# Emptying the TensorE blocks one step later in an order that all engines share, raw q and k copied out and scaled in place, and the sub-keys in one load

## The diff under test

The walk takes the names of the parts, and each engine registers only the parts it has. TensorE's block and its emptying are now separate parts (`qk`/`qk_out` and so on), the emptying one step after the block; merge, out and the scores get one, one and two steps more, and the streams' attention two. The square of a raw q or k block is taken as before, but ScalarE also copies the block out, times its gain, and VectorE multiplies the copy by the root in place, three steps later. In the streams' attention the transposes come one step later, with four buffers for the probabilities. VectorE's and ScalarE's parts inside an attention step change their order. The eight sub-keys come in one 1 MB load into the space of u, and not in 128 KB with each query block.

```diff
 def emptied_by_act(b):
-    return V <= b < MERGE or (MERGE <= b < OUT and b % 2 == 0) or b >= PQ
+    return QK <= b < MERGE or (MERGE <= b < OUT and b % 2 == 0) or b >= PQ
...
+ATTEND_STEPS = (19, 19, 20)
...
         for j in range(DT):
-            glu(g, j)
+            do("glu", g, j)
+            if j >= 1:
+                do("glu_out", g, j - 1)
             pay(COST_GLU[g])
-        for i in range(8):
-            diags(g, i)
-            qk(g, i)
-            pay(COST_QK[g] / 2)
-            conv(g, i)
-            pay(COST_QK[g] / 2)
-        for i in range(4):
-            values(g, i)
-            if i == 0:
-                diags(g, DT)
-            pay(COST_V[g])
-        for s in range(18 + (g != LIVE)):
-            attend(g, s)
+        for s in range(12):
+            if s >= 4:
+                do("heads", g, s - 4)
+            if 3 <= s < 11:
+                do("roots", g, s - 3)
+            if s < 8:
+                do("qk", g, s)
+            else:
+                do("values", g, s - 8)
+            if s == 0:
+                do("glu_out", g, DT - 1)
+            elif s < 9:
+                do("qk_out", g, s - 1)
+            else:
+                do("values_out", g, s - 9)
+            if s < 8:
+                do("diags", g, s)
+                pay(COST_QK[g] / 2)
+                do("conv", g, s)
+            elif s == 8:
+                do("conv_end", g)
+            if 2 <= s < 10:
+                do("sums", g, s - 2)
+            pay(COST_QK[g] / 2 if s < 8 else COST_V[g])
+        do("values_out", g, 3)
+        for s in range(ATTEND_STEPS[g]):
+            do("attend", g, s)
             pay(COST_ATTEND[g])
...
-        for j in range(DT):
-            merge(g, j)
+        for j in range(DT + 1):
+            if j < DT:
+                do("merge", g, j)
+            if j >= 1:
+                do("merge_out", g, j - 1)
             pay(COST_MERGE[g])
-        for i in range(4):
-            out(g, i)
+        for i in range(5):
+            if i < 4:
+                do("out", g, i)
+            if i >= 1:
+                do("out_out", g, i - 1)
             pay(COST_OUT[g])
-        rows(g)
+        do("rows", g)
         pay(6)
-        for h in range(PH + 1):
+        for h in range(PH + 3):
+            if h >= 3:
+                do("scores_out", g, h - 3)
+                weave.scored = PH * FIRST_TILE[g] + (h - 2 if h < PH + 2 else PH * NT[g])
             if h < PH:
-                query(g, h)
-            if h >= 1:
-                scores(g, h - 1)
-                weave.scored = PH * FIRST_TILE[g] + (h if h < PH else PH * NT[g])
+                do("query", g, h)
+            if 1 <= h < PH + 1:
+                do("query_out", g, h - 1)
+            if 2 <= h < PH + 2:
+                do("scores", g, h - 2)
             pay(COST_OUT[g])
...
-            if b >= PQ:
-                h = b - PQ
-                if h >= 2:
-                    sp.wait_ge(aux_ps, AUX * g + RZ + h - 1)
-                elif g >= 1:
-                    sp.wait_ge(aux_ps, AUX * g - 1 + h)
-                sp.dma_start(keys[h % 2], keys_d[h]).then_inc(w_landed[slot], 16)
...
+            if n is not None and n % BLOCKS == PQ + 2:
+                sp.dma_start(u_r[:, 0:2048], keys_d).then_inc(keys_in, 16)
             load(at)
...
             square(SQUARES * g + 8 + i, bank(n)[:, 0:2 * T], 2 * T)
...
+            nc.scalar.activation(dst, bank(n)[:, 0:2 * T].rearrange("p (h t) -> p h t", h=2), ACT.Copy, scale=col(C_GQ + i // 4)).then_inc(blk_act, 1)
...
-                last = nc.vector.scalar_tensor_tensor(dst, bank(n)[:, part * T:(part + 1) * T], col(C_GQ + i // 4), r[:, part * T:(part + 1) * T],
-                                                      ALU.mult, ALU.mult)
...
+            nc.vector.tensor_tensor(dst, dst, r, ALU.mult).then_inc(head_ready, 1)
...
-            if 1 <= k <= 16:
-                turn(k - 1)
-            if k >= 2:
-                weighted(k - 2)
+            if 2 <= k < 18:
+                turn(k - 2)
+            if 3 <= k < 19:
+                weighted(k - 3)
```

More of the change, by code:

```diff
@@ L99, in landed_count @@
 def landed_count(at):
-    return 16 * sum(2 if block_at(k) is not None and block_at(k) % BLOCKS >= PQ else 1 for k in range(at % W_RING, at + 1, W_RING))
+    return 16 * (at // W_RING + 1)
 class Chain:
@@ L182, with __init__, part, __call__ @@
 PIECES = 6
-def walk(norm, glu, diags, qk, values, attend, conv, lnsum, onorm, lnsq, merge, out, rows, query, scores, search, gather, mark=None):
+ATTEND_STEPS = (19, 19, 20)
+class Front:
+    def __init__(self):
+        self.parts = {}
+    def part(self, f):
+        self.parts[f.__name__] = f
+        return f
+    def __call__(self, name, *at):
+        if name in self.parts:
+            self.parts[name](*at)
+def walk(do, gather, search, mark=None):
     weave = Weave(gather, search)
@@ L260, in slot_plan @@
     skip = lambda *_: None
-    walk(*[skip] * 17, mark=lambda name, i: marks.__setitem__(name, i))
+    walk(skip, skip, skip, mark=lambda name, i: marks.__setitem__(name, i))
     grown = [(item_of(marks["attended", 1] + 9), 2), (item_of(marks["attended", LIVE] + 12), 2), (item_of(marks["routed", LIVE] + 12), 3)]
@@ L297, in encoder @@
     kT_r, v_r = sb("kT", 4096), sb("v", 4096)
-    w_r, key_r = sb("w", W_RING * 2048), sb("keys", 2 * 256)
+    w_r = sb("w", W_RING * 2048)
     uv_r, xs4 = sb("uv", FIRST_SLOTS * 2048), sb("xs4", 4 * D)
@@ L324, in encoder @@
     wslot = [w_r[:, s * 2048:(s + 1) * 2048].rearrange("p (c n) -> p c n", c=DT) for s in range(W_RING)]
-    keys = [key_r[:, s * 256:(s + 1) * 256] for s in range(2)]
+    keys = u_r[:, 0:2048].rearrange("p (h k) -> p h k", h=PH)
     uv = [r[:, s * 2048:(s + 1) * 2048] for r, n in ((uv_r, FIRST_SLOTS), (v_r, 2), (kT_r, 2), (w_r, W_RING)) for s in range(n)]
@@ L338, in encoder @@
     diffT = [work[:, 2048 + s * 512:2560 + s * 512] for s in range(2)]
-    sp_probs = [work[:, s * 256:(s + 1) * 256] for s in range(2)]
+    sp_probs = [work[:, 1024 + s * 256:1280 + s * 256] for s in range(4)]
     sT = [work[:, 512 + s * 128:640 + s * 128].rearrange("p (n h q) -> p n h q", n=2, h=4) for s in range(2)]
@@ L501, in _ @@
     def _(pe):
+        front = Front()
         pe.wait_ge(consts_in, 48)
@@ L551, in glu, with sums @@
             by_channel(n, g, (xn[g], xn[g]), first=(j == 0))
-        def head_sums(g, i):
+        @front.part
+        def sums(g, i):
             s = SQUARES * g + 8 + i
@@ L738, in scores @@
                     last = nc.tensor.matmul(aux(a)[:, t * 256 + part * P:t * 256 + (part + 1) * P], qs[h % 2][:, part * T + t * P:part * T + (t + 1) * P],
-                                            keys[h % 2][:, part * P:(part + 1) * P], start=True, stop=True)
+                                            keys[:, h, part * P:(part + 1) * P], start=True, stop=True)
             last.then_inc(aux_ps, 1)
@@ L767, in gather @@
             last.then_inc(v_used, 1)
-        def diags(g, step):
-            pass
+        @front.part
         def conv(g, j):
@@ L788, in conv @@
             nc.tensor.matmul(conv_sum[:, 511:512], ones, ones[:, 0:1], start=True, stop=True).then_inc(conv_ps, 1)
-        walk(norm, glu, diags, qk, values, attend, conv, lnsum, onorm, lnsq, merge, out, rows, query, scores, search, gather)
+        walk(front, gather, search)
     @block.scalar
     def _(act):
+        front = Front()
         act.wait_ge(lam_sum, 1)
@@ L824, in norm, with glu_out @@
             root(g, 0, T_OF[g], 1.0 / D)
-        def glu(g, j):
+        @front.part
+        def glu_out(g, j):
             n = block_number(g, GLU + j)
@@ L832, in glu, with qk_out @@
             nc.scalar.activation(sq[j % 2][:, 0:T], bank(n)[:, T:2 * T], ACT.Sigmoid).then_inc(gate_ready, 1)
-        def qk(g, i):
+        @front.part
+        def qk_out(g, i):
             n = block_number(g, QK + i)
+            T = T_OF[g]
             act.wait_ge(blk_ps, n + 1)
@@ L838, in qk, with roots, values_out @@
                 act.wait_ge(blk_dve, emptied(block_number(g, GLU + 6 + i)))
[L839 to L843, removed]
+            square(SQUARES * g + 8 + i, bank(n)[:, 0:2 * T], 2 * T)
+            h = 2 * (i % 4)
+            if i == 0 and g >= 1:
+                for tile in range(FIRST_TILE[g]):
+                    act.wait_ge(hx_stored[tile], 32)
+            if i < 4:
+                dst = q_o[g][:, h:h + 2, :]
+            elif g == LIVE:
+                dst = kT_s[:, h:h + 2, :]
+            else:
+                dst = kT[:, h:h + 2, g * T:(g + 1) * T]
+            nc.scalar.activation(dst, bank(n)[:, 0:2 * T].rearrange("p (h t) -> p h t", h=2), ACT.Copy, scale=col(C_GQ + i // 4)).then_inc(blk_act, 1)
+        @front.part
+        def roots(g, i):
+            root(g, 1 + i, 2 * T_OF[g], 1.0 / DH)
+        @front.part
+        def values_out(g, i):
             n = block_number(g, V + i)
             first = 2 * g
[L846 to L849, removed]
```

(88 more changed lines are left out.)

92 lines of the change are left out of this document (47 added, 45 removed).

## What the kernel has to compute

```python
def layer_forward(x, cache_k, cache_v, cache_conv, lambda_init, ...):
    xn = rms_norm(x, g_mix)
    q, k, v, c, gt = jnp.split(xn @ w_in, SPLITS, axis=-1)
    q = rms_norm(q.reshape(B, T, N_HEADS, 2, HEAD_DIM), g_qn)
    k = rms_norm(k.reshape(B, T, N_HEADS, 2, HEAD_DIM), g_kn)
    ...
    o = prompt_attention(q, k, v, lam)      # or diff_attend over cache + new keys
    o = (rms_norm(o, g_sub) * (1.0 - lambda_init)).reshape(B, T, ATTN_WIDTH)
    attn_out = o @ w_attn_out
    conv_out, conv_state = conv_branch(c, hist, ...)   # GLU, 31 taps, LayerNorm, silu, matmul
    ga, gc = jnp.split(jax.nn.sigmoid(gt + b_gate), 2, axis=-1)
    h = x + (ga * attn_out + gc * conv_out) @ w_out
    y = h + peer(rms_norm(h, g_ffn), w_pq, sub_keys, expert_u, expert_v)

def peer(xn, ...):                          # per block of 128 tokens, 8 heads, top 16
    q = (xt @ w_pq).reshape(PEER_BLOCK, PEER_HEADS, 2, D_KEY_HALF)
    s = jnp.einsum('thpd,hpkd->thpk', q, sub_keys)
    ts, ti = lax.top_k(s, PEER_TOPK)
    ...
    u = expert_u[idx]
    act = gelu(jnp.einsum('thkd,td->thk', u, xt))
    return jnp.einsum('thk,thkd->td', g * act, expert_v[idx])
```

## Where the time went without the edit

| | before |
|---|---|
| median of three runs | 2937.18 us |
| profiled execution, its own time | 2940.86 us |
| its span | 2938.6 us |
| PE busy | 1904.7 us (65%) |
| PEld busy | 1287.6 us (44%) |
| DVE busy | 1468.8 us (50%) |
| ACT busy | 814.4 us (28%) |
| POOL busy | 704.8 us (24%) |
| DMA | 881.68 MB, mean 300 GB/s |
| gather queue | 673.75 MB, 57.1% of 16 engines' span |
| chain that ended last | PE 48%, DMA 24%, DVE 13%, ACT 8%, issue 5% |

### One profiled run, no edit

One profiled execution on the slowest core, in us unless ns is written; L12 is line 12 of the kernel. 1 busy time (PEld: TensorE's weight loads), 2 busy tenths in 40 slices (PEclk: granted clock), 3 DMA queues, 4 the chain that ended last, 5 costly groups with the idle time before them and its releaser, 6 DMA issues.

```text
span 2938.6 us, 29852 instructions
## 1 busy us (share of the span) xinstructions
PE 1904.7 (65%) x10756; PEld 1287.6 (44%) x10756; DVE 1468.8 (50%) x4045; ACT 814.4 (28%) x1665; POOL 704.8 (24%) x650
## 2 busy tenths in 40 slices
PE   8997795368979766587847588665675533324333
PEld 6885684245656533255535466443554300000000
DVE  1534101245566567444533366655433577757764
ACT  1544401013455233611121267224311101101100
POOL 0000000212322213222311133312221444434441
PEclk9996897688999857698978789755787756556665
DMA  4220243769987867688967999967798899999997
GB/s 170 88 85 31 86 157 121 266 244 394 381 328 300 323 247 304 253 344 342 368 270 298 337 385 379 408 253 302 310 388 309 341 419 419 419 360 418 419 420 315
DMA packets 135586, 881.68 MB, mean 300 GB/s; under 512 B 14992, under 2 KB 24592, under 8 KB 33424
## 3 DMA queue, kind: packets, MB, share of 16 engines
q0 software_dynamic: 92880, 673.75, 57.1%
q1 hardware_dynamic: 27040, 170.32, 15.6%
q10 hardware_dynamic: 15520, 35.72, 3.8%
HBM read 859.75 MB, written 19.98 MB: 299 GB/s over the span
## 4 chain that ended last, share of the span: by engine, by line
PE 48%; DMA 24%; DVE 13%; ACT 8%; issue 5%; POOL 2%; ACTq 0%; DVEq 0%; SPq 0%; POOLq 0%
PE psum L516 24%; DMA uv<-in_exp_uv,idx 11%; PE psum L765 8%; PE psum L787 5%; PE psum L523 4%; DVE uv L1370 4%; DMA w<-in_exp_uv,idx 2%; DMA xs<-hx 2%; DMA keys<-in_keys 2%; DMA kT<-in_exp_uv,idx 2%; ACT L816 2%; DMA v<-in_exp_uv,idx 1%; POOL uv L492 1%; ACT L1020 1%; PE psum L636 1%
## 5 line engine op out<-in xcount | busy, mean ns | idle before, releaser
L492 POOL DMA_INDIRECT uv<-in_exp_uv,idx x475 | 516.3, 1087 | 1883.6 <-PE psum L765 1254.6
L765 PE MATMUL psum<-uv,wst 128*32 128x512 f32 x1900 | 488.7, 886 | 487.1 <-DVE wst L1352 425.7
L1370 DVE CUSTOM_DVE_ANT_0 uv<-uv,xs 128x1024 f32<-128x1024 f32 x475 | 571.6, 1220 | 235.6 <-DMA uv<-in_exp_uv,idx 164.5
L516 PE MATMUL psum<-xn,w 128*128 128x256 f32 (+1 forms) x3072 | 627.3, 368 | 65.6 <-DMA keys<-in_keys 49.7
L516 PEld LDWEIGHTS psum<-xn,w 128*128 128x128 f32 x3072 | 544.4, 207 | 185.2 <-issue 71.1
L765 PEld LDWEIGHTS psum<-uv,wst 128*32 128x32 f32 x1900 | 83.5, 140 | 677.0 <-DVE wst L1352 485.3
L1020 ACT ACTIVATE small<-small 128x4 f32<-128x4 f32 x160 | 32.8, 205 | 797.3 <-DVE small L1370 792.0
L765 PE MATMUL psum<-v,wst 128*32 128x512 f32 x320 | 146.0, 894 | 78.6 <-DVE wst L1352 78.6
L1348 DVE TENSOR_TENSOR small<-small,res 128x4 f32<-128x4 f32 x160 | 26.2, 164 | 286.1 <-ACT small L1020 283.0
L1042 ACT ACTIVATE work<-consts,cols 128x128 f32<-128x128 f32 x512 | 154.1, 387 | 10.1 <-PE psum L787 9.3
L787 PE MATMUL psum<-u,work 128*128 128x256 f32 x640 | 144.7, 385 | 0.0
(11 more groups left out here) (177 smaller groups left out, 2634.0 us busy)
## 6 DMA issues: line engine op xcount, KB each, us to landing
w<-in_wts SPq DMA_DIRECT2D x144, 1024.0 KB, 8.7
xs<-hx ACTq DMA_DIRECT2D x20, 512.0 KB, 11.9
w<-in_caches SPq DMA_DIRECT2D x8, 1024.0 KB, 9.8
uv<-in_exp_uv,idx POOLq DMA_INDIRECT x475, 12.2
srch<-scs ACTq DMA_DIRECT2D x40, 128.0 KB, 7.1
scs<-work ACTq DMA_DIRECT2D x16, 256.0 KB, 7.8
keys<-in_keys SPq DMA_DIRECT2D x24, 128.0 KB, 7.3
hx<-y ACTq DMA_DIRECT2D x5, 512.0 KB, 4.0
```

Of the source, the lines that this page charges most:

```text
L492: nc.gpsimd.indirect_dma_start(out=uv[SLOT[m]], out_offset=None, in_=exp_uv, in_offset=bass.IndirectOffsetOnAxis(ap=idx[k % IDX_RING][:, 4 ...
L516: last = nc.tensor.matmul(bank(n)[:, part * T:(part + 1) * T], wslot[position(n) % W_RING][:, k, part * P:(part + 1) * P], halves_of[part] ...
L765: last = nc.tensor.matmul(psum[32 * j:32 * j + 32, s, :], wst[k % 2][:, j, :], uv[SLOT[item_of(4 * k + j)]][:, D + s * 512:D + (s + 1) * 512],
L1370: nc.vector.tensor_tensor_reduce(row, row, xs[:, j, :], 1.0, 0.0, ALU.mult, ALU.add, a_dot[k % 2][:, j:j + 1]).then_inc(dots, 1)
```

## On the chip

Faster: a run takes 3.7% less time than it did.

The kernel after takes 2830.61 us (median of four runs, 2825.03 to 2833.94) against 2937.16 us of the kernel before: a ratio of 0.9634, 95% interval 0.9617 to 0.9651, or 107 us less. The profiled execution spans 2828.9 us.

What follows compares the result with a forecast made beforehand. From 560 to 2315 us it saw waits between engines in walk order, nothing full; the last stretch near DMA's limit. Terms 140 + 35 + 48 = 223 us, cut to 190, gave 2745 us, 8 in 10 between 2650 and 2860.

Steps and rivals of the forecast that it cites:

- 140 us for the delay: Merge steps, 560 to 2315 us: emptying blocks one step later removes half of TensorE's 275.6 us of waits for wst.
- The forecast's discount: 690 to 1020 us: DMA full, then 0.80 busy, so faster steps run into transfers; 190 us taken of 223.
- its opening: Between about 560 and 2315 us no engine and no queue is full; each engine works strictly in walk order.
- the three block banks: Merge steps of two blocks: TensorE waits for a free bank as long as it waited for wst, 275.6 us.
- 48 us net: About 27 gathers leave the last stretch: 73 us less there, about 25 us more on TensorE ahead of it.
- its 3.64 us on TensorE: Ahead of the last stretch: each added quad costs TensorE 3.64 us, about 25 us in all.
- 35 were forecast: Queries: one early load of all keys takes most of the 49.7 us of waits for a head's keys, 35 us.
- The forecast's way to the other side: Merge: bank waits replace the 275.6 us, later scores delay searches, some 40 us more, about 2975 us; slower 0.09.

## Review

### Why the prediction was right, and what it missed

The forecast was 2745 us, between 2650 and 2860; the measured 2830.61 us lies in that range and on the forecast side, but the gain is 107 us where 192 was forecast.

**The main cause is the one forecast: emptying a block one step later.** With that delay alone (with its raw copies and its order inside attention, but the keys in pieces, before's number of gathers in the fronts and the convolution's add in its old place) the kernel took 2817.49 us, 118 us less than before. In before, VectorE waited for a block's end, emptied it, and only then did the dot products that TensorE's next expert matmuls need (in one merge step 9.05 us idle on VectorE; TensorE had one quad, the work on four gathers, ready behind the block and then stood idle for 4.86 us). In after, the emptying of the same block waits for nothing. Over the merge steps of groups 1 and 2, VectorE's wait for a block's end fell from 158.0 to 12.4 us, and group 1's merge went from 196.7 to 174.2 us with one quad more in it.

**The size of it was met by other means than the forecast's.** The forecast took 140 us for the delay, as half of TensorE's 275.6 us of waiting for wst, the weights that VectorE makes from the dot products. With the delay alone that wait fell only from 256.5 to 199.6 us, 57 us, counted to the end of the last front in each kernel. VectorE no longer waits for blocks, but its wait for gathers to land in the main buffers rose from 74.0 to 249.4 us, and wst needs those gathers; this is read from the waits. The forecast's discount pointed at this limit (merge in after has a DMA share of 1.00 at 406 GB/s), though its opening said that no queue is full in the stretch. Most of the rest of the 118 us was in no term of the forecast. TensorE was busy 1215.2 us and not 1266.0 in the fronts, for the same blocks and as many gathers; its waits for search results fell from 44.9 to 20.0 us; and its waits for VectorE in the streams' attention, where the forecast took nothing, fell from 42.5 to 19.4 us. New waits took part of that back, the longest 21.3 us. That 118 us lies near 140 is in part luck.

**The step that was missed: the change also moved a wait.** The forecast let the q and k stages gain like the others and had no term for a new wait there. But the diff also put VectorE's add of the convolution's PSUM bank behind the step's dot products, and with one such bank TensorE could not begin the next convolution. Group 1's q and k stage grew from 215.7 to 246.1 us. With the add put ahead of the gathers again the stage took 203.5 us and the kernel 2778.63 us: 52 us given back, more than half of the 86 us between forecast and result. The forecast had looked for new waits on the three block banks, not on the bank that only the convolution uses.

**The gathers moved forward: direction right, size half.** The steps that the change adds also pay for gathers, which leave the last stretch. The forecast counted 27 (the walk places 28 more) and took 48 us net for them. Without these payments the kernel took 2855.18 us, so they are worth 25 us: the last stretch gives 70 us back, and the fronts take 52 of them, where 25 were counted. The forecast charged a quad only its 3.64 us on TensorE. That part came as counted: TensorE was busy 25 us longer in the fronts. What it left out is about as much again in waits. TensorE's waits for search results are 41.6 us in the fronts with the payments and 22.2 without, and its waits at the change to a new tile of tokens 49.7 and 6.9 us (without the payments VectorE's wait for the tokens holds up one block instead, by 19.5 us). The longest, 33.9 us, stands behind group 1's last block, where nothing runs beside it while VectorE waits 27.88 us for the tile's tokens to land. This is read from the traces; no run moves the change of tile alone. Put into the kernel before, such payments cost 40 us net (2977.08 us), and there these two waits grew by 44 and 40 us. Why they grew less with the delay was not separated.

**The keys in one load: on before alone 56 us, on top of the delay 18 us**, where 35 were forecast. With the keys in pieces the kernel after took 2848.73 us. In part the two take away the same time: the delay with the keys in pieces already brings group 0's queries from 175.0 to 124.0 us, and the one load then takes 1.6 us more there, where on before it took 11.2. Ahead of the last stretch the waits for keys fell only from 49.7 to 35.9 us with the delay; why removing the 35.9 gained no more than 18 us is open.

**The forecast's way to the other side did not come**: it feared that TensorE would wait for one of the three block banks in each merge step, and in after no such wait shows. The convolution's bank did what it feared of them.

Taken together: minus 118 for the delay, plus 52 for the moved add, minus 25 for the payments and minus 18 for the keys is minus 109, against 107 measured. The last three are each undone from after, the first is added to before; undone one by one they take 9 us off after, undone together 13. What no run separates is the share of the raw copies and of the streams' attention inside the 118 us. By stage, group 2's attention (the streams) went from 205.6 to 182.5 us in that run, which the 118 us include, and group 1's from 215.9 to 224.2 us.

### What to carry to other kernels

Where all engines follow one order, an emptying one step late lets the engines work beside the matmul instead of after it; but for each part that moves, ask which single buffer it frees and what now stands ahead of it in its queue, above all loads that may land late. A wait that goes may only make room for the next: here VectorE's wait for blocks became one for landings, so the gain is not the size of the wait. Filler work in steps with no main work beside it costs more than its share of one engine, above all where it brings a wait of its own, as a new tile's tokens did here. Two cures for the same time need not add up, so each is measured alone and on top of the other.

### What the hardware showed that was not expected

A wait in front of TensorE can be paid twice, as idle time and then at a lower clock. Two quads of 16 matmuls each in one merge step of before, the first right behind a block, the second after 4.86 us without matmuls (stretch, us, busy us of PE, PEld, DVE, ACT, POOL, PE clock, DMA share, GB/s):

```profile
1274.50:1276.40 1.90, 1.90 (x17) 0.42 (x16) 1.68 (x3) 0.00 (x0) 0.00 (x0) 1.00 0.98 323
...
1281.30:1284.90 3.60, 3.60 (x17) 0.62 (x17) 3.60 (x8) 0.00 (x0) 1.59 (x2) 0.50 0.98 394
```

The granted clock is 1.00 in the first and 0.50 in the second, and the same work takes 1.90 and 3.60 us. The Trainium skill (TensorE: Matmul & The Clock Gate, What's actually happening) lists two states of the clock, 2.4 and 1.2 GHz; the rows agree. Over the whole kernel the same 10756 matmuls were busy 1904.7 us before and 1863.6 us after, 41 us less without any work taken out; how much of that is the clock is not split out.
